# Both modulations take w_ada in slabs of 128 full-width rows, and half of the S5 output powers move

### What does this kernel compute?

```python
mod = (jax.nn.silu(c) @ w_ada + b_ada)[:, None, :]      # w_ada: 1024 x 6144, c: two rows
sh1, sc1, g1, sh2, sc2, g2 = jnp.split(mod, 6, axis=-1)
h = rmsnorm(x, norm1) * (1.0 + sc1) + sh1
z = h @ w_in                                            # RG-LRU, gate and S5 inputs
...
mix = jnp.concatenate([rmsnorm(y_lru, gn_lru), rmsnorm(y_s5, gn_s5)], axis=-1) @ w_out
x = x + g1 * mix
h = rmsnorm(x, norm2) * (1.0 + sc2) + sh2
x = x + g2 * peer(h, peer_wq, peer_keys, peer_u, peer_v)
```

### What does the change do?

The first modulation reads w_ada in eight slabs of 128 rows by 2048 columns instead of four blocks of 1024 rows by 512 columns; the second in two times eight such slabs instead of sixteen blocks of 1024 rows by 256 columns. Each slab is multiplied into four banks, which stay open over the eight slabs. The order of the first loads is: slabs 0 and 1, the input x after slab 0 has landed, slab 2, and slabs 3 to 7 after x. The second half of the S5 output powers and the masking of `dd` move behind the first `modulated`; ScalarE copies all four rows of the first modulation after its square roots. Several semaphores of the `lam` steps are merged into two (left out below).

```diff
@@ -316,17 +316,19 @@
             load(prm[:, :], A["pack"], "params_in")
             load(ar(BADA, P, 48), A["b_ada"][0].rearrange("(j p) -> j p", p=P), "b_ada_in")
             load(ddg, A["ddiag"], "params_in")
-            wv = A["w_ada"].rearrange("(k p) n -> p k n", p=P)
+            def load_first(k):
+                load(ar(WADA[k // 2] + 2048 * (k % 2), 2048), A["w_ada"][P * k:P * k + P, 0:2048], f"w_ada_in{min(k, 6)}")
+
             wi = A["w_in"].rearrange("(k p) n -> p k n", p=P)
-            for n in range(4):
-                if n == 1:
-                    sp.wait_ge(s("w_ada_in0"), 16)
-                    load(ar(X0, 8192).rearrange("p (k d) -> p k d", k=8), A["xp"], "x_in")
-                    load(ar(X0 + 8192, 1024, DSEQ), A["xs"], "x_in")
-                if n == 2:
-                    sp.wait_ge(s("x_in"), 32)
-                load(ar(WADA[n], 4096).rearrange("p (k n) -> p k n", k=8), wv[:, :, 512 * n:512 * n + 512],
-                     f"w_ada_in{n}")
+            load_first(0)
+            load_first(1)
+            sp.wait_ge(s("w_ada_in0"), 16)
+            load(ar(X0, 8192).rearrange("p (k d) -> p k d", k=8), A["xp"], "x_in")
+            load(ar(X0 + 8192, 1024, DSEQ), A["xs"], "x_in")
+            load_first(2)
+            sp.wait_ge(s("x_in"), 32)
+            for k in range(3, 8):
+                load_first(k)
             load(ar(WU, 4096).rearrange("p (k n) -> p k n", k=8), wi[:, :, 1024:1536], "w_us_in")
 
             stage_emptied(sp, "us")
@@ -346,8 +348,8 @@
                     sp.dma_start(O["conv_s"][:, m, :], ar(XAS + 67 * m + 64, 3)).then_inc(s("states_out"), 16)
 
             def load_mod(n):
-                load(ar(MODB[n % 5], 2048).rearrange("p (k n) -> p k n", k=8),
-                     wv[:, :, 2048 + 256 * n:2048 + 256 * n + 256], f"w_ada_in{n % 5}")
+                k, c0 = n % 8, 2048 + 2048 * (n // 8)
+                load(ar(MODB[n % 5], 2048), A["w_ada"][P * k:P * k + P, c0:c0 + 2048], f"w_ada_in{n % 5}")
 
             sp.wait_ge(s("state_ready"), 1)
             load_mod(0)
@@ -365,10 +367,11 @@
             load_mod(2)
             sp.wait_ge(s("yl_ready"), 1)
             for n in range(3, NMOD // 2):
-                if n >= 5 and n % 2 == 0:
-                    sp.wait_ge(bank_full, where["modB", (n - 5) // 2] + 1)
-                elif n >= 5:
-                    sp.wait_ge(s("mod_done"), (n - 5) // 2 + 1)
+                if n >= 5:
+                    if (n - 5) % 8 == 7:
+                        sp.wait_ge(bank_full, where["modB", (n - 5) // 2] + 1)
+                    else:
+                        sp.wait_ge(s("mod_done"), n - 4 - (n - 4) // 8)
                 load_mod(n)
 
             stage_emptied(sp, "y")
@@ -627,13 +630,14 @@
             pe.wait_ge(s("b_ada_in"), 16)
             b = bank_for(pe, "biasT", 0)
             full(nc.tensor.transpose(b[:, 0:48], ar(BADA, P, 48), ident[0:48, 0:48]))
-            for n in range(4):
-                b = bank_for(pe, "mod", n)
-                pe.wait_ge(s(f"w_ada_in{n}"), 16)
-                w = ar(WADA[n], 4096).rearrange("p (k n) -> p k n", k=8)
-                for k in range(8):
-                    last = mm(b[0:2, :], cs[:, k, :], w[:, k, :], start=k == 0, stop=k == 7)
-                full(last)
+            banks = [bank_for(pe, "mod", n) for n in range(4)]
+            for k in range(8):
+                pe.wait_ge(s(f"w_ada_in{min(k, 6)}"), 32 if k > 5 else 16)
+                for n in range(4):
+                    last = mm(banks[n][0:2, :], cs[:, k, :], ar(WADA[k // 2] + 2048 * (k % 2) + 512 * n, 512),
+                              start=k == 0, stop=k == 7)
+                    if k == 7:
+                        full(last)
 
             def rows_to_columns(stage, rows_of, at, n_cols):
                 stage_emptied(pe, rows_of)
@@ -746,18 +750,18 @@
                                   start=False, stop=r == 1)
                 full(last)
 
-            for n in range(NMOD // 2):
-                half = n % 2
-                if half == 0:
-                    b = bank_for(pe, "modB", n // 2)
-                pe.wait_ge(s(f"w_ada_in{n % 5}"), 16 * (n // 5 + (2 if n % 5 < 4 else 1)))
-                w = ar(MODB[n % 5], 2048).rearrange("p (k n) -> p k n", k=8)
+            for h in range(2):
+                banks = [bank_for(pe, "modB", 4 * h + n) for n in range(4)]
                 for k in range(8):
-                    last = mm(b[0:2, 256 * half:256 * half + 256], cs[:, k, :], w[:, k, :], start=k == 0, stop=k == 7)
-                if half == 0:
-                    last.then_inc(s("mod_done"), 1)
-                else:
-                    full(last)
+                    c = 8 * h + k
+                    pe.wait_ge(s(f"w_ada_in{c % 5}"), 16 * (c // 5 + 2))
+                    for n in range(4):
+                        last = mm(banks[n][0:2, :], cs[:, k, :], ar(MODB[c % 5] + 512 * n, 512),
+                                  start=k == 0, stop=k == 7)
+                        if k == 7:
+                            full(last)
+                    if k < 7:
+                        last.then_inc(s("mod_done"), 1)
             rows_to_columns("modT", "modB", MROW, NMOD)
             stage_emptied(pe, "modT")
             for q in range(6):
...
@@ -1031,7 +1035,6 @@
                 b = filled(act, "mod", n)
                 done(nc.scalar.copy(ar(MROW0 + 512 * n, 512, 2), b[0:2, :]))
 
-            mod_row(0)
             act.wait_ge(s("x_in"), 32)
             for t in range(NTILE):
                 n = cols(t)[1]
@@ -1042,7 +1045,7 @@
             act.wait_ge(s("mean_squares_ready"), 2)
             av(ssq[:, 18:26], ssq[:, 9:17], ACT.Sqrt).then_inc(s("roots_ready"), 1)
             av(ssq[0:DSEQ, 26:27], ssq[0:DSEQ, 17:18], ACT.Sqrt).then_inc(s("roots_ready"), 1)
-            for n in range(1, 4):
+            for n in range(4):
                 mod_row(n)
 
             act.wait_ge(s("a1_ready"), 1)
...
@@ -1485,16 +1488,14 @@
             f4 = lambda off, k: ar(off, PAIRS * k * GS).rearrange("p (a k i) -> p a k i", a=PAIRS, k=k)
             dup = lambda v, k: q3(v).unsqueeze(2).to_broadcast([P, PAIRS, k, GS])
             pb = lambda v, k: v.unsqueeze(3).to_broadcast([P, PAIRS, k, GS])
-            for a in range(2):
+            def output_powers(a):
                 h8 = slice(8 * a, 8 * a + 8)
                 cmul(f4(OC, 9)[:, h8], f4(OC + 2304, 9)[:, h8], dup(par("cre"), 9)[:, h8], dup(par("cim"), 9)[:, h8],
                      pb(pw[:, 0], 9)[:, h8], pb(pw[:, 1], 9)[:, h8],
                      ar(TMP1152, 1152).rearrange("p (a k i) -> p a k i", a=8, k=9), neg=True,
                      flag=f"oc_ready{a}")
-            dve.wait_ge(s("const_ready"), 3)
-            dd = ddg.rearrange("p (g i) -> p g i", g=G)
-            link(tt(dd, dd, ident[0:GS, 0:GS].unsqueeze(1).to_broadcast([GS, G, GS]), ALU.mult))
-
+
+            output_powers(0)
             dve.wait_ge(s("ssq1"), NTILE)
             rnorm(ssq[:, 0:9], ssq[:, 9:18], ssq[:, 18:27], 8, 1, DM, 1)
             for t in range(NTILE):
@@ -1519,6 +1520,10 @@
             dve.wait_ge(s("a1_ready"), 1)
             modulated(dve, "dve", "h1T", HT, a1, 0)
 
+            output_powers(1)
+            dve.wait_ge(s("const_ready"), 3)
+            dd = ddg.rearrange("p (g i) -> p g i", g=G)
+            link(tt(dd, dd, ident[0:GS, 0:GS].unsqueeze(1).to_broadcast([GS, G, GS]), ALU.mult))
             stage_emptied(dve, "h1T")
             E = [ar(EE + SFLAT * r, SFLAT).rearrange("p (a n) -> p a n", a=PAIRS) for r in range(2)]
             for r, v, c in ((0, 1.0, 14), (1, 0.0, 12)):
```

More of the change, by code:

```diff
@@ L1019, in _ @@
             av(s5c[:, 4, :], s5c[:, 1, :], ACT.Exp, scale=float(L)).then_inc(s("s5_mag_ready"), 1)
[L1021 to L1024, removed]
+            act.wait_ge(s("lam_steps"), 1)
+            av(lrc[:, 4:8], lrc[:, 0:4], ACT.Exp, scale=-1.0).then_inc(s("lam_from_act"), 1)
+            act.wait_ge(s("lam_steps"), 2)
+            av(lrc[:, 12:16], lrc[:, 8:12], ACT.Ln).then_inc(s("lam_from_act"), 1)
             for f in range(2):
@@ L1100, in _ @@
                         done(last)
-            act.wait_ge(s("lam_ready"), 1)
+            act.wait_ge(s("lam_steps"), 3)
             act.wait_ge(emptied["act"], empties(where["gate", 23] + 1, "act"))
@@ L1380, in _ @@
             link(ts(lrc[:, 16:20], par("lam"), -1.0, None, ALU.mult))
[L1381 to L1384, removed]
+            tt(lrc[:, 0:4], par("lam"), lrc[:, 16:20], ALU.max).then_inc(s("lam_steps"), 1)
+            dve.wait_ge(s("lam_from_act"), 1)
+            ts(lrc[:, 8:12], lrc[:, 4:8], 1.0, None, ALU.add).then_inc(s("lam_steps"), 1)
+            dve.wait_ge(s("lam_steps"), 2)
             link(ts(lrc[:, 20:24], lrc[:, 8:12], 1.0, None, ALU.is_equal))
-            dve.wait_ge(s("lam_ln_ready"), 1)
+            dve.wait_ge(s("lam_from_act"), 2)
             link(ts(lrc[:, 8:12], lrc[:, 8:12], -1.0, None, ALU.add))
@@ L1395, in _ @@
```

(2 more changed lines are left out.)

### What did one profiled run look like?

How to read it: one execution, slowest core, us unless ns; L and a number is a source line. 1 busy time by engine, 2 the same in 40 slices (tenths; PEclk the granted TensorE clock), 3 DMA queues, 4 the chain that set the end, 5 groups by cost and what they waited for, 6 DMA issues and landing times.

```text
span 3123.7 us, 46663 instructions
## 1 busy us (share of the span) xinstructions
PE 2933.8 (94%) x15780; PEld 2366.1 (76%) x15780; DVE 2539.8 (81%) x5703; ACT 811.8 (26%) x1592; POOL 1506.1 (48%) x1211
## 2 busy tenths in 40 slices
PE   6999899999998577699999999999999999999997
PEld 2566465577776476688888888888888888888886
DVE  6381334459999999699999999999999999999998
ACT  3213221244444699211111111111111111111112
POOL 0000000016667100566777667776667766677662
PEclk8999999999999799899999999999999999999998
DMA  5012642399998467999999999999999999999996
GB/s 207 6 54 43 175 145 84 120 326 338 334 332 312 163 178 200 397 392 388 396 394 388 391 395 390 393 385 397 394 388 393 392 391 391 392 393 392 387 393 252
DMA packets 343889, 959.34 MB, mean 307 GB/s; under 512 B 37200, under 2 KB 135552, under 8 KB 333520
## 3 DMA queue, kind: packets, MB, share of 16 engines
q0 software_dynamic: 147456, 536.94, 43.8%
q1 hardware_dynamic: 175552, 412.59, 37.0%
q10 hardware_dynamic: 20784, 8.67, 1.1%
HBM read 841.10 MB, written 116.85 MB: 307 GB/s over the span
## 4 chain that ended last, share of the span: by engine, by line
PE 79%; DVE 9%; ACT 5%; issue 3%; DMA 2%; ACTq 1%; SPq 0%; POOL 0%; DVEq 0%
PE ps L966 32%; PE ps L955 25%; PE ps L849 5%; PE ps L721 4%; ACT arena L1261 2%; PE ps L671 2%; PE ps L816 2%; DMA arena<-in_w_ada 2%; PE ps L832 2%; DVE arena L1744 2%; ACT arena L1278 2%; DVE arena L1366 2%; PE ps L811 2%; DVE arena L1739 1%; PE ps L791 1%
## 5 line engine op out<-in xcount | busy, mean ns | idle before, releaser
L966 PE MATMUL ps<-w,v_rows 128*128 128x320 f32 (+1 forms) x4096 | 1033.6, 405 | 0.0
L966 PEld LDWEIGHTS ps<-w,v_rows 128*128 128x128 f32 x4096 | 763.1, 190 | 203.2
L593 POOL DMA_INDIRECT ring<-in_vt,arena x512 | 702.7, 1373 | 284.9 <-DVE y_rows L1906 190.5
L593 POOL DMA_INDIRECT ring<-u_table,arena x512 | 559.3, 1092 | 453.9 <-DVE ring L1892 212.9
L955 PE MATMUL ps<-h_hi,u_hi 128*128 128x320 f32 (+1 forms) x2048 | 653.8, 319 | 26.3 <-DVE u_lo L1366 24.4
L1906 DVE SCALAR_TENSOR_TENSOR y_rows<-ring,s5c,y_rows 128x1024 f32<-128x1024 f32 x512 | 652.7, 1275 | 1.0 <-DMA ring<-in_vt,arena 1.0
L1892 DVE SCALAR_TENSOR_TENSOR ring<-ring,h_rows 128x1024 f32<-128x1024 f32 x512 | 623.6, 1218 | 13.8 <-DMA ring<-u_table,arena 7.3
L955 PE MATMUL ps<-h_hi,u_lo 128*128 128x320 f32 (+1 forms) x2048 | 607.7, 297 | 0.0
L955 PE MATMUL ps<-h_lo,u_hi 128*128 128x320 f32 (+1 forms) x2048 | 607.4, 297 | 0.0
L1300 ACT ACTIVATE w<-ps 128x320 f32<-128x320 f32 (+1 forms) x256 | 104.8, 411 | 1231.9 <-PE ps L955 1227.7
L955 PEld LDWEIGHTS ps<-h_hi,u_hi 128*128 128x128 f32 x2048 | 390.2, 191 | 33.3 <-DVE u_lo L1366 24.9
(11 more groups left out here) (252 smaller groups left out, 3073.5 us busy)
## 6 DMA issues: line engine op xcount, KB each, us to landing
u_turn<-in_ut SPq DMA_DIRECT2D x128, 512.0 KB, 5.3
u_table<-u_turn SPq DMA_DIRECT2D x128, 512.0 KB, 4.0
u_raw<-in_ut SPq DMA_DIRECT2D x128, 512.0 KB, 6.8
v_rows<-in_vt SPq DMA_DIRECT2D x64, 1024.0 KB, 9.1
c_raw<-coef_dram SPq DMA_DIRECT2D x64, 576.0 KB, 8.8
coef_dram<-arena SPq DMA_DIRECT2D x8, 4096.0 KB, 15.9
arena<-in_w_ada SPq DMA_DIRECT2D x16, 1024.0 KB, 15.8
arena<-in_w_ada SPq DMA_DIRECT2D x4, 2048.0 KB, 13.1
```

Of the source, the lines that this page charges most:

```text
L593: nc.gpsimd.indirect_dma_start(out=slot(n), out_offset=None, in_=table, in_offset=bass.IndirectOffsetOnAxis(ap=uvi[:, at:at + 1], axis=0)) ...
L966: last = mm(ps[4 + m % 4][:, 0:width], seg(v_in_buf, 2048 * r + 1024 * e + P * d, P), seg(w_in_buf, ow, width), start=n == 0, stop=n == 3)
```

### How long did it take before?

| what | value |
|---|---|
| time, median of 3 (range) | 3130.32 us (3127.39 to 3133.55) |
| profiled execution: time, span | 3125.47 us, 3123.7 us |
| TensorE busy | 2933.8 us (94%) |
| VectorE busy | 2539.8 us (81%) |
| ScalarE busy | 811.8 us (26%) |
| GpSimd busy | 1506.1 us (48%) |
| mean granted TensorE clock | 0.971 |

### What was predicted before the run?

TensorE was taken to set the end, waiting on late w_ada in two stretches before its main loop. Gains of 6 and 13 us summed to 19 us, giving 3111 us, between 3101 and 3122.

### Faster or slower?

The kernel needs nearly the same time, 0.41% less.

| what | before | after |
|---|---|---|
| time, median of 6 (range) | 3130.39 us (3127.26 to 3133.55) | 3117.01 us (3114.03 to 3120.94) |
| ratio, 95% interval | | 0.9959 [0.9946, 0.9971] |
| profiled execution: time, span | 3125.47 us, 3123.7 us | 3119.05 us, 3117.3 us |
| TensorE busy | 2933.8 us (94%) | 2936.7 us (94%) |
| VectorE busy | 2539.8 us (81%) | 2539.0 us (81%) |

The kernel became 13.4 us faster. The two profiled executions differ by only 6.4 us, because the one of before lies 4.9 us under its median and the one of after 2.0 us over its own.

A forecast was written before the change was run, and what follows sets the result against it.

The forecast's parts named there:

- TensorE's work in both modulations stays the same and only its waiting shrinks: Before TensorE's main loop: late w_ada costs waiting; first modulation keeps six slabs, 21 us, second 55 us of passes.
- the first modulation ends 6 us sooner: First modulation: two slabs consumed early, the third landing some 3 to 5 us before the old 2 MB block; 6 us gained.
- VectorE must keep up: First modulation: half of the output powers, 8 us in all, leaves VectorE's way and falls into the 62 us projection.
- the second modulation ends 13 us sooner: Second modulation, 73.8 us before: 8 KB rows make issues cheap, some 5 us of waiting left; 13 us gained.
- the work of the second modulation is 55 us: Second modulation after the change: TensorE's 128 passes of 0.43 us each, 55 us.
- what follows moves along: After the second modulation: everything later depends on it and shifts earlier with it; no further size given.
- TensorE could idle between slabs and lose the gain to the clock: Second modulation: clock falls to 1.2 GHz, half of 55 us doubles, 27 us more, 3138 us; slower given 0.03.
- The sum: Whole kernel: 6 us from the first modulation plus 13 us from the second, 19 us, giving 3111 us.

### Why the prediction came out as it did

The main cause of the 13.4 us is that w_ada arrives sooner, in both modulations. In the second one this is due to the length of the rows that a load reads: rows of 8 KB instead of 1 KB alone, with everything else as before, shorten the stage from 74.41 to 67.31 us; the change as a whole brings it to 67.11 us. In the first one, read from the traces and not taken apart by runs, it is the smaller pieces in a new order: the projection starts 5.94 us sooner, since the input is requested at 9.27 instead of 11.80 us and is there 2.97 us earlier (ScalarE starts to square it at 24.26 instead of 27.23 us), and TensorE then needs only 1 MB more to go on, not 2 MB (2.24 instead of 5.20 us later).

- That TensorE's work in both modulations stays the same and only its waiting shrinks: right. The six slabs took 23.74 us after 23.75 us, and the passes of the second modulation 57.3 us after 59.1 us.
- That the first modulation ends 6 us sooner: right in size, by 5.94 us in the two profiled executions, but the step that it was built on was too small. The third slab was to land 3 to 5 us before the second block of before, with the same work behind it; TensorE could go on with it 5.93 us earlier (26.50 against 32.43 us). The forecast gave no source for the 1 to 3 us beyond its step, so that it hit the size was partly luck. Executions of the same first stage spread by 3 us; over three executions each the projection starts at 71.3 us (old form: 73.00, 69.97, 70.87) and at 65.1 us (slabs: 67.06, 64.06, 64.21), 6.2 us apart. With the first modulation alone changed the kernel took 3124.12 us, against 3129.26 us before.
- That VectorE must keep up, and that half of the output powers therefore leaves its way: not needed. With the powers kept in their old place the projection began 10.93 us after the turning of the input started, with them moved 11.12 us. The slack was small, though: the powers in their old place hold ScalarE's square roots back until 46.6 us, against 38.3 us, and its copies of the modulation's rows stand behind them. The last copy began at 48.85 us; at 0.6 us a copy this leaves, as an estimate from these rows, about half a microsecond.
- That the second modulation ends 13 us sooner, with some 5 us of waiting left and its work at 55 us: this term was mis-sized. It gained 7.30 us. The mechanism, long rows that make loads cheap, was the right one. The waiting of before was put at 18 us (73.8 less 56 of work); the timeline has 14.6 us, as the passes took 59.1. The 12.71 us that the forecast counted as the wait of one block is the time that its transfer took, of which TensorE waited 7.60 us. After the change 7.7 us of waiting are left and not 5, the passes take 57.3 us and not 55, and the turning of the rows starts 2.08 us after the last pass, where it was 0.66 us.
- What that term left out is ScalarE's traffic in the same stretch. With the stores and reloads of the S5 outputs taken out of the changed kernel the stage took 61.39 us, 5.7 us less: 4.1 us of waiting, nearly all of it for the fourth slab, which shares the transfer engines with the stores, 1.4 us because ScalarE copies the modulation's rows only after the reload, and 0.2 us in the passes. That these 5.7 us are just what was missing from the 13 is partly chance: without that traffic the passes were 2.1 us above the 55 forecast and the waits 1.4 us below the 5.
- That the work of the second modulation is 55 us: 2 us too little. Most of what the passes took above it goes with the clock: behind the wait of 6.21 us the mean granted clock was 0.84 of 2.4 GHz for 10 us from 357 us, and 1.00 from 367 us on; without the traffic, behind a wait of 2.12 us, it was 0.83 for 10 us from 350 us.
- That what follows moves along: right as far as the traces can tell. TensorE reaches the retrieval's first query matmul at 595.9 instead of 608.8 us; that the gain lasts to the end is shown by the medians, as the profiled execution of before went through the retrieval 6.5 us faster than that of after.
- That TensorE could idle between slabs and lose the gain to the clock, the way named as the strongest to a slower kernel: it did not come to that. TensorE waited twice, 1.52 and 6.21 us. The granted clock was 1.00 from 338 to 347 us, across the first wait, and fell only around the second; once the fourth slab had landed, 104 passes ran in 46.69 us without a recorded wait.
- The sum: 19 us less were forecast (3111 us), 13.4 us were measured (3117.01 us); the 5.7 us by which the second modulation fell short are the difference.

The faster loads made the other queue slower: the S5 outputs were ready to be reloaded 44.8 us after their first store, against 27.2 us before, and 41.0 us with the longer rows of the second modulation as the only change. The Trainium skill, page "DMA: Bandwidth & Descriptors", section "Queues, rings and completion order", says that each transfer engine goes round the queues that have work and drains a whole packet of one before it goes to the next. By that rule a queue with longer packets takes a larger share. The traces agree in direction: the mean packet of w_ada grew from 1.0 to 6.8 KB (15.77 MB in 15744 and in 2304 packets), that of ScalarE's queue stayed at 0.36 KB (4.47 MB in 12544). But the profile's packets here are nearly all single rows of a partition (15 loads of 1024 rows, or of 128), while the section speaks of some 9 to 17 descriptors in one; no run shows what the engines take turns by, so this cause of the slower stores is a reading and not shown.

What stays open: whether the long rows help by the cheaper issue (median 3.95 us before, 0.33 us after) or by the faster landing (16.0 to 7.4 us). Both changed together in every run. The forecast divided 58.89 us by 15 issues; that stretch also holds 11.9 us in which SyncE waited for VectorE and TensorE, though the median issue is much the same as its 3.9 us. The trace of before speaks against a fixed price of an issue: the second and third of the 15 took 0.58 and 0.37 us, and only the later ones, issued with more loads under way, took 2 to 5 us. In the first modulation the order of the loads, the smaller pieces and the longer rows (8 KB instead of 2 KB) were not tried apart; their shares there are read from the trace alone.

### What carries over to other kernels?

When a stream of weights gates TensorE, look at the length of its contiguous rows first: here the same bytes in rows of 8 KB instead of 1 KB took 7 us out of a stage of 74 us, and no reordering of the matmuls was needed for it. Before the freed time is booked as gain, look at what else uses the transfer engines in that stretch and what the next engine does in between: here the faster stream slowed the S5 outputs beside it, and ScalarE, which had to wait for them, then held the last step. Work that is moved "out of the way" is worth nothing unless the trace shows that something waited for it.

### What was not expected of the hardware?

Two executions of the same code differ by 3 us within the first 73 us, nearly all of it by TensorE's clock. The granted clock of TensorE in two executions whose first stage is the same code, the kernel before and then the one with only the second modulation changed (stretch, its length, PE busy and passes, granted clock, DMA share, GB/s):

```profile
...
32.00:55.00 23.00, 22.57 (x46) 0.86 0.66 243
57.00:61.00 4.00, 4.00 (x29) 0.74 0.02 4
...
```

```profile
...
55.00:59.00 4.00, 3.61 (x32) 1.00 0.02 4
32.00:55.00 23.00, 22.31 (x48) 0.92 0.68 250
...
```

The 48 passes took 23.75 us at a clock of 0.86 of full, and 22.33 us at 0.92; the turning of the rows that follows (57 to 61 us in the first, 55 to 59 us in the second) had 0.74 and 1.00, and took 5.10 and 3.73 us. In both TensorE had stood idle for 12 us before the passes. So a difference of two or three microseconds between two profiled executions does not by itself tell anything of a change in this stage.
